# Norms of three quads and of HGRN's output: squares added in pairs on VectorE before TensorE sums them

### What is the reference?

```python
def rmsnorm(x, w):
    xf = x.astype(jnp.float32)
    y = xf * lax.rsqrt(jnp.mean(xf * xf, axis=-1, keepdims=True) + EPS)
    return (y * w.astype(jnp.float32)).astype(x.dtype)

# in layer_forward; x is (B, T, 1024), og and o_rec are (B, T, 512)
xn = rmsnorm(x, norm_mix_w)
z = xn @ w_in
...
o_a = rmsnorm(o_rec.astype(x.dtype) * jax.nn.sigmoid(og), hgrn_norm_w)
...
mix = (jax.nn.sigmoid(g_a) * (o_a @ w_a_out) + jax.nn.sigmoid(g_b) * (o_b @ w_b_out)) @ w_o
h = x + mix
```

### What was edited?

The norms of quads 1 to 3 and the four norms of HGRN's output add squares in pairs on VectorE, in place, in bf16. TensorE then takes one product with ones for each pair. For a quad, eight products become four, with four additions; for HGRN's output four become two, with two additions. Over the kernel that is twenty products fewer and twenty additions more. Quad 0 and the sample unit keep their sums. TensorE waits for the additions where it waited for the squares; some other waits get new counts or fall away, where another already covers them. On TensorE, the second product of quad 1 moves behind eight small products.

```diff
@@ pe_mix_pass, quad 1
-        e.wait_ge(act_sq, 5)
-        for k in range(2):
-            r = e.matmul(ps[6][:, 0:512], onesb, sqx[0][:, 0:1024].rearrange("p (k t) -> p k t", k=2)[:, k, :], start=k == 0, stop=False)
-        r.then_inc(pe_norm, 1)
-        e.wait_ge(act_sq, 6)
-        for k in range(2):
-            r = e.matmul(ps[6][:, 0:512], onesb, sqx[1][:, 0:1024].rearrange("p (k t) -> p k t", k=2)[:, k, :], start=False, stop=False)
-        r.then_inc(pe_norm, 1)
+        e.wait_ge(dve_xn, 4)
+        e.matmul(ps[6][:, 0:512], onesb, sqx[0][:, 0:1024].rearrange("p (k t) -> p k t", k=2)[:, 0, :], start=True, stop=False).then_inc(pe_norm, 1)
 
         e.wait_ge(pool_k, 4)
         for i in range(2):
             for k in range(4):
                 r = e.matmul(ps[3][:, 64 * i + 128 * k:64 * i + 128 * k + 64], kt[0][:, 64 * i + 256 * k:64 * i + 256 * k + 128], qt[0][:, 64 * i + 128 * k:64 * i + 128 * k + 64], start=True, stop=True)
         r.then_inc(pe_k, 1)
+
+        e.wait_ge(dve_xn, 5)
+        e.matmul(ps[6][:, 0:512], onesb, sqx[1][:, 0:1024].rearrange("p (k t) -> p k t", k=2)[:, 0, :], start=False, stop=False).then_inc(pe_norm, 1)
...
@@ pe_mix_pass, HGRN's output of quad 0
-        e.wait_ge(act_sq, 9)
-        for k in range(4):
-            r = e.matmul(ps[5][:, 0:512], onesb, sq[k], start=k == 0, stop=k == 3)
+        e.wait_ge(dve_oa, 5)
+        for k in range(2):
+            r = e.matmul(ps[5][:, 0:512], onesb, sq[2 * k], start=k == 0, stop=k == 1)
         r.then_inc(pe_mix, 1)
...
@@ dve_mix_pass, quad 1
         e.scalar_tensor_tensor(out=kt[0].rearrange("p (c t) -> p c t", t=128)[:, :, 0:64], in0=tf[0].rearrange("p (c t) -> p c t", t=64), scalar=1.0, in1=cum[0][:, 1:513].rearrange("p (c s) -> p c s", s=64), op0=ALU.add, op1=ALU.mult).then_inc(dve_qk, 1)
+
+        e.wait_ge(act_sq, 5)
+        e.tensor_tensor(out=sqx[0][:, 0:1024].rearrange("p (k t) -> p k t", k=2)[:, 0, :], in0=sqx[0][:, 0:1024].rearrange("p (k t) -> p k t", k=2)[:, 0, :], in1=sqx[0][:, 0:1024].rearrange("p (k t) -> p k t", k=2)[:, 1, :], op=ALU.add).then_inc(dve_xn, 1)
+        e.wait_ge(act_sq, 6)
+        e.tensor_tensor(out=sqx[1][:, 0:1024].rearrange("p (k t) -> p k t", k=2)[:, 0, :], in0=sqx[1][:, 0:1024].rearrange("p (k t) -> p k t", k=2)[:, 0, :], in1=sqx[1][:, 0:1024].rearrange("p (k t) -> p k t", k=2)[:, 1, :], op=ALU.add).then_inc(dve_xn, 1)
+
         e.wait_ge(pe_k, 6)
...
@@ dve_mix_pass, HGRN's output of quad 0, between the statistics and the scans of quad 1
+        e.wait_ge(act_sq, 9)
+        e.tensor_tensor(out=sq[0], in0=sq[0], in1=sq[1], op=ALU.add)
...
+        e.wait_ge(act_sq, 10)
+        e.tensor_tensor(out=sq[2], in0=sq[2], in1=sq[3], op=ALU.add).then_inc(dve_oa, 1)
```

More of the change, by code:

```diff
@@ L464, in pe_mix_pass @@
         r.then_inc(pe_o, 1)
-        e.wait_ge(act_sq, 7)
-        for k in range(2):
-            r = e.matmul(ps[6][:, 0:512], onesb, sqx[0][:, 0:1024].rearrange("p (k t) -> p k t", k=2)[:, k, :], start=False, stop=False)
+        e.matmul(ps[6][:, 0:512], onesb, sqx[0][:, 0:1024].rearrange("p (k t) -> p k t", k=2)[:, 0, :], start=False, stop=False)
         for k in range(4):
             r = e.matmul(ps[4][:, 128 * k:128 * k + 128], kh[k][:, 256:384], vt[2][:, 128 * k:128 * k + 128], start=True, stop=True)
[L473 to L476, removed]
+        e.wait_ge(dve_xn, 6)
+        e.matmul(ps[6][:, 0:512], onesb, sqx[1][:, 0:1024].rearrange("p (k t) -> p k t", k=2)[:, 0, :], start=False, stop=True).then_inc(pe_norm, 1)
         e.wait_ge(act_gate, 1)
@@ L534, in pe_mix_pass @@
         r.then_inc(pe_g, 1)
-        e.wait_ge(dve_xn, 4)
+        e.wait_ge(dve_xn, 7)
         e.wait_ge(act_gate, 7)
@@ L630, in pe_mix_pass @@
         e.wait_ge(act_gate, 13)
-        for k in range(2):
-            r = e.matmul(ps[4][:, 0:512], onesb, sqx[0][:, 0:1024].rearrange("p (k t) -> p k t", k=2)[:, k, :], start=k == 0, stop=False)
-        r.then_inc(pe_norm, 1)
+        e.matmul(ps[4][:, 0:512], onesb, sqx[0][:, 0:1024].rearrange("p (k t) -> p k t", k=2)[:, 0, :], start=True, stop=False).then_inc(pe_norm, 1)
         e.wait_ge(act_fq, 17)
@@ L638, in pe_mix_pass @@
         r.then_inc(pe_v, 1)
-        for k in range(2):
-            r = e.matmul(ps[4][:, 0:512], onesb, sqx[1][:, 0:1024].rearrange("p (k t) -> p k t", k=2)[:, k, :], start=False, stop=False)
-        r.then_inc(pe_norm, 1)
+        e.matmul(ps[4][:, 0:512], onesb, sqx[1][:, 0:1024].rearrange("p (k t) -> p k t", k=2)[:, 0, :], start=False, stop=False).then_inc(pe_norm, 1)
         e.wait_ge(pool_k, 6)
@@ L653, in pe_mix_pass @@
         r.then_inc(pe_k, 1)
[L655 to L659, removed]
+        e.wait_ge(dve_xn, 8)
+        e.matmul(ps[4][:, 0:512], onesb, sqx[0][:, 0:1024].rearrange("p (k t) -> p k t", k=2)[:, 0, :], start=False, stop=False)
         for k in range(8):
             r = e.matmul(ps[7][:, 0:512], w_og_v[:, k, 0:128], xn_v[0][:, k, :], start=k == 0, stop=k == 7)
[L663 to L668, removed]
+        e.wait_ge(dve_xn, 9)
+        e.matmul(ps[4][:, 0:512], onesb, sqx[1][:, 0:1024].rearrange("p (k t) -> p k t", k=2)[:, 0, :], start=False, stop=True).then_inc(pe_norm, 1)
         for k in range(8):
@@ L720, in pe_mix_pass @@
             r = e.matmul(ps[2][:, 0:512], w_u_v[:, k, 384:512], xn_v[0][:, k, :], start=k == 0, stop=k == 7)
-        e.wait_ge(dve_sc, 8)
+        e.wait_ge(dve_sc, 5)
         e.wait_ge(act_gate, 17)
@@ L753, in pe_mix_pass @@
         r.then_inc(pe_v, 1)
-        e.wait_ge(act_sq, 12)
+        e.wait_ge(act_sq, 15)
         for k in range(2):
@@ L762, in pe_mix_pass @@
             r = e.matmul(ps[4][:, 0:512], xn_v[1][:, k, 256:384], w_v_v[:, k, :], start=k == 0, stop=k == 7)
-        e.wait_ge(act_sq, 13)
+        e.wait_ge(act_sq, 16)
         for k in range(2):
@@ L784, in pe_mix_pass @@
         r.then_inc(pe_g, 1)
-        e.wait_ge(act_sq, 14)
+        e.wait_ge(act_sq, 17)
         for k in range(2):
@@ L799, in pe_mix_pass @@
         r.then_inc(pe_o, 1)
-        e.wait_ge(dve_oa, 5)
+        e.wait_ge(dve_oa, 6)
         for k in range(2):
@@ L815, in pe_mix_pass @@
         r.then_inc(pe_mix, 1)
-        e.wait_ge(dve_oa, 6)
+        e.wait_ge(dve_oa, 7)
         for k in range(2):
@@ L825, in pe_mix_pass @@
         r.then_inc(pe_o, 1)
-        e.wait_ge(dve_oa, 7)
+        e.wait_ge(dve_oa, 8)
         for k in range(4):
@@ L854, in pe_mix_pass @@
         r.then_inc(pe_fq, 1)
-        e.wait_ge(dve_xn, 9)
+        e.wait_ge(dve_xn, 14)
         e.wait_ge(act_gate, 23)
@@ L864, in pe_mix_pass @@
         r.then_inc(pe_s, 1)
-        e.wait_ge(act_sq, 15)
-        for k in range(4):
-            r = e.matmul(ps[1][:, 0:512], onesb, sq[k], start=k == 0, stop=k == 3)
+        e.wait_ge(dve_oa, 10)
+        for k in range(2):
+            r = e.matmul(ps[1][:, 0:512], onesb, sq[2 * k], start=k == 0, stop=k == 1)
         r.then_inc(pe_mix, 1)
@@ L888, in pe_mix_pass @@
         r.then_inc(pe_s, 1)
-        e.wait_ge(dve_fq, 9)
+        e.wait_ge(dve_fq, 7)
         for k in range(8):
@@ L926, in pe_mix_pass @@
         r.then_inc(pe_fq, 1)
-        e.wait_ge(dve_sc, 9)
+        e.wait_ge(dve_sc, 6)
         for k in range(8):
@@ L930, in pe_mix_pass @@
         r.then_inc(pe_fq, 1)
[L932 to L937, removed]
+        e.wait_ge(dve_sc, 7)
+        e.matmul(ps[1][:, 0:512], onesb, sqx[0][:, 0:1024].rearrange("p (k t) -> p k t", k=2)[:, 0, :], start=True, stop=False).then_inc(pe_norm, 1)
+        e.wait_ge(dve_fq, 8)
         for k in range(8):
             r = e.matmul(ps[2][:, 0:512], w_og_v[:, k, 384:512], xn_v[1][:, k, :], start=k == 0, stop=k == 7)
-        for k in range(2):
-            r = e.matmul(ps[1][:, 0:512], onesb, sqx[1][:, 0:1024].rearrange("p (k t) -> p k t", k=2)[:, k, :], start=False, stop=False)
-        r.then_inc(pe_norm, 1)
+        e.matmul(ps[1][:, 0:512], onesb, sqx[1][:, 0:1024].rearrange("p (k t) -> p k t", k=2)[:, 0, :], start=False, stop=False).then_inc(pe_norm, 1)
         e.wait_ge(dve_qk, 18)
@@ L948, in pe_mix_pass @@
         r.then_inc(pe_k, 1)
[L950 to L953, removed]
+        e.wait_ge(dve_xn, 15)
+        e.matmul(ps[1][:, 0:512], onesb, sqx[0][:, 0:1024].rearrange("p (k t) -> p k t", k=2)[:, 0, :], start=False, stop=False).then_inc(pe_norm, 1)
         for k in range(8):
@@ L965, in pe_mix_pass @@
         r.then_inc(pe_v, 1)
[L967 to L970, removed]
+        e.wait_ge(dve_xn, 16)
+        e.matmul(ps[1][:, 0:512], onesb, sqx[1][:, 0:1024].rearrange("p (k t) -> p k t", k=2)[:, 0, :], start=False, stop=True).then_inc(pe_norm, 1)
         for k in range(8):
@@ L1029, in pe_mix_pass @@
         r.then_inc(pe_k, 1)
-        e.wait_ge(dve_sc, 12)
+        e.wait_ge(dve_sc, 9)
         for k in range(4):
@@ L1033, in pe_mix_pass @@
         r.then_inc(pe_k, 1)
-        e.wait_ge(dve_sc, 13)
+        e.wait_ge(dve_sc, 10)
         for k in range(8):
@@ L1045, in pe_mix_pass @@
         r.then_inc(pe_k, 1)
```

(123 more changed lines are left out.)

98 lines of the change are left out of this document (51 added, 47 removed).

### Where does the old version spend its time?

One profiled execution on the slowest core, in us unless ns is written; L12 is line 12 of the kernel. 1 busy time (PEld: TensorE's weight loads), 2 busy tenths in 40 slices (PEclk: granted clock), 3 DMA queues, 4 the chain that ended last, 5 costly groups with the idle time before them and its releaser, 6 DMA issues.

```text
span 1058.5 us, 18834 instructions; the slowest of 8 cores (1050.5 to 1058.5 us)
## 1 busy us (share of the span) xinstructions
PE 1007.7 (95%) x5433; PEld 485.9 (46%) x5533; DVE 731.5 (69%) x1172; ACT 530.6 (50%) x1061; POOL 489.3 (46%) x638
## 2 busy tenths in 40 slices
PE   5899999998999999999999999999999799999995
PEld 1444564454444446544444445555444344444442
DVE  4778969673445555534988788888888576666665
ACT  3678687854223232322666666777665022222224
POOL 2435647573345533321543454655439434344443
PEclk9999999999999999999999999999999899999998
DMA  9972264499598867928991314931274936474422
GB/s 172 205 174 87 78 205 134 106 198 188 148 231 258 232 173 175 240 61 216 188 173 45 71 44 92 174 86 41 85 157 141 231 111 195 124 216 120 113 79 70
DMA packets 78915, 154.51 MB, mean 146 GB/s; under 512 B 40032, under 2 KB 46560, under 8 KB 75104
## 3 DMA queue, kind: packets, MB, share of 16 engines
q1 hardware_dynamic: 69168, 115.49, 36.7%
q0 software_dynamic: 9648, 37.82, 22.2%
HBM read 129.46 MB, written 50.90 MB: 170 GB/s over the span
## 4 chain that ended last, share of the span: by engine, by line
PE 70%; DMA 7%; issue 6%; DVE 6%; POOL 5%; ACT 4%; SPq 1%; DVEq 0%; POOLq 0%; ACTq 0%
PE bank L4286 26%; PE bank L3882 10%; PE bank L4599 7%; PE bank L4573 5%; PE bank L3964 5%; DVE arena L4780 2%; DMA arena<-w_b 1%; DMA arena<-arena 1%; DMA arena<-xpT 1%; PE bank L4580 1%; DMA arena<-w_fq 1%; PE bank L4282 1%; PE bank L4594 1%; ACT arena L4312 1%; DMA arena<-st_h 1%
## 5 line engine op out<-in xcount | busy, mean ns | idle before, releaser
L4286 PE MATMUL bank<-arena 128*128 128x512 bf16 x1376 | 304.3, 379 | 1.9 <-issue 0.2
L4286 PEld LDWEIGHTS bank<-arena 128*128 128x128 bf16 x1408 | 136.8, 98 | 161.3 <-issue 0.6
L4429 POOL TENSOR_TENSOR arena<-arena 128x512 bf16<-128x512 f32 x88 | 111.8, 1270 | 150.1 <-ACT arena L4296 148.0
L4312 ACT ACTIVATE arena<-bank,arena 128x512 f32<-128x512 f32 x176 | 135.7, 775 | 71.3 <-PE bank L4286 71.2
L4345 DVE SCALAR_TENSOR_TENSOR arena<-bank,arena 128x511 f32<-128x511 f32 x176 | 131.1, 745 | 45.3 <-ACT arena L4314 45.3
L3882 PE MATMUL bank<-arena 128*128 128x512 bf16 (+1 forms) x754 | 136.3, 338 | 0.8
L4352 DVE SCALAR_TENSOR_TENSOR arena<-bank,arena 128x510 f32<-128x510 f32 x176 | 127.9, 741 | 0.0
L4599 PE MATMUL bank<-arena 128*128 128x512 bf16 x527 | 118.9, 379 | 1.5
L3882 PEld LDWEIGHTS bank<-arena 128*128 128x128 bf16 x768 | 66.9, 98 | 67.2
L4599 PEld LDWEIGHTS bank<-arena 128*128 128x128 bf16 x539 | 52.3, 98 | 65.9 <-issue 3.7
L4780 DVE TENSOR_TENSOR arena<-arena,bank 128x512 f32<-128x512 f32 x76 | 50.3, 683 | 36.5 <-PE bank L4599 28.9
(11 more groups left out here) (1554 smaller groups left out, 1685.0 us busy)
## 6 DMA issues: line engine op xcount, KB each, us to landing
arena<-w_up POOLq DMA_DIRECT2D x22, 512.0 KB, 11.4
d_g<-arena SPq DMA_DIRECT2D x20, 512.0 KB, 2.8
arena<-d_g SPq DMA_DIRECT2D x20, 512.0 KB, 9.7
arena<-w_in POOLq DMA_DIRECT2D x8, 1024.0 KB, 22.0
arena<-xp SPq DMA_DIRECT2D x16, 512.0 KB, 7.9
d_h<-arena SPq DMA_DIRECT2D x16, 512.0 KB, 6.4
arena<-d_h SPq DMA_DIRECT2D x16, 512.0 KB, 4.9
y_p<-arena SPq DMA_DIRECT2D x15, 512.0 KB, 2.9
```

What stands on the lines that cost most here:

```text
L4286: r = e.matmul(b, wv[:, k, a * P:(a + 1) * P], x2v[q % 2][:, k, :], start=k == 0, stop=k == 7)
L4312: e.activation(out=y[:, a * 512:(a + 1) * 512], in_=b, func=AF.Identity, scale=cwc(2, c), bias=cbc(c))
L4429: e.tensor_tensor(out=r_g[t4 % 2][:, (j % 4) * 512:(j % 4 + 1) * 512], in0=y[:, 0:512], in1=y[:, 512:1024], op=ALU.mult).then_inc(pool_g, 1)
```

### How long did it take before?

| | |
|---|---|
| time, median of 3 runs | 1062.02 us (1061.27 to 1063.77) |
| the profiled execution's own time | 1060.3 us |
| its span, slowest core | 1058.5 us (all cores 1050.5 to 1058.5) |
| TensorE busy | 1007.7 us, 95% |
| VectorE busy | 731.5 us, 69% |
| ScalarE busy | 530.6 us, 50% |
| GpSimd busy | 489.3 us, 46% |
| chain of waits | TensorE 70%, DMA 7%, VectorE 6%, GpSimd 5%, ScalarE 4% |

### What did the forecast say?

The prediction took TensorE, almost without a gap between about 50 and 230 us, as the bound. Its sum was 1062.0 - 4.3 (products removed) + 1.5 (waits) = 1059.2 us, 8 times in 10 between 1056.8 and 1062.8 us.

### Did it help?

The kernel needs nearly the same time, 0.29% more.

| | before | after |
|---|---|---|
| time, median of 12 runs each | 1060.04 us | 1062.58 us |
| ratio, with its 95% interval | | 1.0029 (1.0017 to 1.0040) |
| the profiled execution's own time | 1060.3 us | 1062.66 us |
| its span, slowest core | 1058.5 us | 1060.9 us |
| TensorE busy | 1007.7 us | 1002.8 us |

The kernel became slower by 0.29%, about 3.1 us. TensorE did lose 4.9 us of work, and stands longer than that. Medians here are over all executions, while ratios leave out the slow ones, in which cores ran at a lower granted clock; the last experiment's profiled execution was such a one (two cores at 0.81 in the mix pass), so its mean positions are over the six other cores, which ran at 1.00 from 50 to 235 us like those of every other kernel.

What follows compares the result with a forecast made beforehand.

Steps and rivals of the forecast that it cites:

- Twenty products are worth 4.3 us, each counts as long as nothing becomes late.: TensorE, first pass and start of the merge: twenty removed products at 0.215 us each give at most 4.3 us.
- The additions take 0.41 to 0.68 us, 8 to 14 us in all, and fit in VectorE's idle time.: VectorE: twenty added additions, bracketed by a copy and an f32 addition, fit on average; tightest window has 6.8 us idle.
- I take back 1 to 2 us for waits of scans, scores and copies behind an addition.: VectorE's program order: work behind an addition comes up to 0.7 us later, and TensorE waits for a few of them.
- The way to the other side: Late ScalarE square delays VectorE's addition and scans behind: 7 us against 4.3, about 1064.8 us; slower by over 0.2%: 0.12.
- The w_b transfer moves with TensorE.: 14.65 us transfer ending at 245.13 us: should start earlier with TensorE's products, keeping most gain, less perhaps 0.3 us.

Runs made afterwards that it cites:

- the last experiment: The whole change with four sums moved one group of products later in TensorE's list, against the kernel before: 1058.50 us against 1058.62, ratio 0.9995.

### Why was the prediction wrong?

It forecast 1059.2 us, 2.8 us faster, with a chance of 0.12 for slower by over 0.2%. The kernel became slower, ratio 1.0029 (1.0017 to 1.0040), about 3.1 us. The bare time, 1062.58 us, lies inside the range of 1056.8 to 1062.8 only by luck: the forecast was counted down from 1062.02 us, the median of three runs, where the kernel before has 1060.04 us over twelve.

**Main cause.** The sums on TensorE now wait for additions that stand behind other work in VectorE's order. Four of them held TensorE for 1.34, 1.34, 0.83 and 0.91 us, mean over the cores, 4.4 us, at places where it had no wait before. With all twenty additions kept and only these four groups of products moved one group later on TensorE, the ratio to the kernel before was 0.9995 (0.9982 to 1.0007), where the same kernel without the move stood at 1.0033 (1.0018 to 1.0048): 4.0 us. The account by ratios: twenty products fewer gave 2.5 us, the additions' work and the waits left over took 2.0 us, the four places 4.0 us, together 3.5 us slower.

Each of these three terms is uncertain by over 1 us, and that 4.4 and 4.0 us are so close is partly chance, for a wait is not yet a delay. With HGRN's four sums alone changed, TensorE was 0.9 us later at 85 us, behind the first of the four waits, and only 0.1 us at 110, as waits that it had there before were gone. In the whole change, moving that sum had gained nothing by 110 us (both kernels within 0.1 us of the kernel before). The delay of the change came at the norm of quad 3 (+0.1 us at 158 us, +1.0 at 161) and at the sum of quad 2 (+1.0 at 200 us, +2.0 at 202).

**"Twenty products are worth 4.3 us, each counts as long as nothing becomes late."** The 0.215 us each was about right, as TensorE's busy time fell by 4.9 us. The worth was not. With the twenty products taken out and no addition made the kernel was only 2.5 us faster (ratio 0.9976, 0.9962 to 0.9989). A TensorE that is 49.24 us busy of 50 looks like the only limit, but other engines deliver just in time. Taken ahead, it stood 0.9 us, mean over the cores, for ScalarE's table load and activation in quad 1 (0.1 before), and 0.4 and 0.6 us at two places in quad 2 (0.2 at each before).

**"The additions take 0.41 to 0.68 us, 8 to 14 us in all, and fit in VectorE's idle time."** Their sum was 12.6 us, inside the bracket. Most took 0.39 to 0.43 us; three took 1.37 to 1.48, beside GpSimd operations. Of the four that held TensorE two were among these long ones and a third took 0.83 us. Fitting on average said nothing about the place: the squares of quad 0 were ready at 82.7 us, and the addition ended at 85.3.

**"I take back 1 to 2 us for waits of scans, scores and copies behind an addition."** This is the step that failed most. It priced the wrong wait: it looked for operations behind the additions and gave the additions' own readers no price. Such waits behind do exist (at the first product that needs quad 3's key copy TensorE stood 0.6 us on the mean, 0.2 before), but TensorE stood 4.4 us for additions alone, over twice what was set aside, and moving four readers gave 4.0 us back.

**The way to the other side** was nearly it. It had four HGRN sums and three quads at 1 us each and 1064.8 us (its numbers add up to 1064.7); by cause it named a late square and scans behind it, while at these four places the squares were in time and VectorE's own queue was late. TensorE stood for late squares only at quad 1's norm, 0.6 us on the mean both before and after; VectorE waited 0.95 us for one at quad 3's norm on the slowest core, where a transfer had held it 1.8 us before. Three HGRN sums and one quad had the waits. The forecast gave such waits no term in its sum, and 0.12 was far too little for them.

**"The w_b transfer moves with TensorE."** This is the load of a weight that TensorE needs at 245 us, and it did move: it started 2.0 us later after the change (mean over the cores), and 1.5 us earlier with the products simply removed. The 0.3 us set aside for it is not in the forecast's sum. After the change TensorE's wait for it was no longer than before on the mean (2.3 us before, 1.9 after).

**What stays open.** With the twenty additions made but read by no product, the ratio was 1.0011 (0.999 to 1.0032), against 0.9976 with none. The difference of the middles is 3.7 us; by the kernel with the four sums moved (0.9995) the additions' work and the waits left over cost only about 2.0 us. The intervals overlap. How much is VectorE's load, and how much a wait that only the kernel with the unread additions has (ScalarE waits for an addition before it writes a buffer again), wasn't separated. Nor was the last 1 us or so of the change's loss traced, between 1.9 us at 235 us and 3.1 us at the end, nor what each of the four places is worth in the whole kernel's time.

### What carries over to other kernels?

When work moves from a busy engine to one with idle time, the price is not only its duration (here about 2.0 us, with the waits left over) but the handover: for each new result, compare when the consumer arrives with when the producer's queue reaches it, including an operation beside it that doubles or triples its length. If the consumer arrives first, put another group of its work in between; here that one move of four groups gave 4.0 us, where taking out the twenty products gave 2.5. And what is gained by taking work from an engine that is 98% busy depends on the waits right behind it, which an idle time of nearly zero does not show: here 2.5 us came of 4.3. The same holds for a wait: follow the engine's position to the next places where it stood before, as the 0.9 us lost at the first sum had shrunk to 0.1 us within 25 us.

### What did the runs show of the hardware that was not expected?

An addition of 128x512 bf16 in SBUF took 0.39 to 0.43 us on VectorE in most places, and 1.37 to 1.48 us in three, each time beside a GpSimd operation on 128x512 tiles of SBUF. On the slowest core seven of the twenty took over 0.5 us, and each of them ended 0.28 us after a GpSimd operation, as if it made nearly no progress beside it. It isn't the addition's own: before the change the scan at quad 0's place took 2.23 us, and 1.22 with the addition ahead of it. Nor does it always fall on VectorE: an addition at 135.3 us took 0.41 us beside a GpSimd operation that took 1.99 us there, where the next one of the same form took 1.28.
